# A decoder layer on eight cores: second FFN product with rows on partitions, next norm inside the first, output projection in single blocks

## The diff under test

- `wout`: each block of rows goes through its chain by itself, in the order that `wout_order` gives (M: product, first norm and residual; N: second norm; T: transpose; U: the first two up tiles on the first 256 rows, after blocks 0 and 1). The sum of the two halves' squares is made on ScalarE. The normed rows go to a tile of their own, `h2T`, and no longer to `hT`.
- `up`: the first two tiles go over the rows that are left. The next pass's `norm` runs a block at a time behind up tiles 3 to 6.
- `down`: rows lie on partitions and 512 output columns are streamed, in two halves, each over four weight tiles of 1024 inputs by 512 columns. No transposes follow. The last norm reads the product from PSUM, and DVE makes the output in place in `X1`, from where it is stored.
- The input rows for the residual of blocks 2 and up have buffers of their own (`xin`), loaded once the convolution's matmuls are done. `X1` shares memory with tiles of the next pass, so the next pass's elementwise stage waits for the last two stores.

```diff
+    def wout_order(p):
+        for step in ("M0", "M1", "N0", "M2", "N1", "T0", "M3", "T1", "N2") + (("M4",) if p == 0 else ()) + ("U0", "T2", "N3", "U1", "T3") + (("N4", "T4") if p == 0 else ()):
+            yield step[0], int(step[1])
+    def up_segs(p, i):
+        return [(0, 256), (256, 512)] + segs(p)[1:] if i < UPH else segs(p)      # UPH = 2
+    NORM_AT = {3: 0, 4: 1, 5: 2, 6: 3}
...
# PE
         def wout(p):
-            for b0 in range(0, nblk(p), 2):
-                pair = [b for b in (b0, b0 + 1) if b < nblk(p)]
...
+            for step, b in wout_order(p):
+                r = rows(b)
+                if step == "M":
+                    for hf in range(2):
                         q.wait_ge(*wready("wout", p, hf))
...
+                elif step == "T":
                     q.wait_ge(*on("dve.h2", p, b))
...
+                elif step == "U":
+                    q.wait_ge(*on("act.h2T", p, 1))
+                    up_part(p, b, [0])
+
+        def up_part(p, i, parts):
+            q.wait_ge(*wready("up", p, i))
+            w, sg = wt("up", p, i), up_segs(p, i)
+            for oc in range(4):
+                for si in parts:
+                    c0, c1 = sg[si]
+                    k = bank(ALL, ("up", p, i, oc, si), ("dve.aT", p, i, oc, si))
+                    for kc in range(KC):
+                        m = P.matmul(psb[k][:, 0:c1 - c0], lhsT=w[:, kc, oc * 128:(oc + 1) * 128], rhs=h2T[:, kc, c0:c1], start=(kc == 0), stop=(kc == KC - 1))
+                    m.then_inc(*done("pe.mm", "up", p, i, oc, si))
 
         def up(p):
...
             for i in range(8):
-                tile("up", p, i, range(4), hT, segs(p), lambda oc, si: [("dve.aT", p, i, oc, si)])
+                n = len(up_segs(p, i))
+                up_part(p, i, range(1, n) if i < UPH else range(n))
+                if p + 1 < NPASS and i in NORM_AT:
+                    norm_block(p + 1, NORM_AT[i])
 
         def down(p):
-            for i in range(8):
-                tile("down", p, i, [0], aT, segs(p), lambda oc, si: [("act.fT", p, i, si)], nk=32)
-
-        def fout(p):
...
+            for hf in range(2):
+                ks = [bank(ALL, ("down", p, b, hf), ("dve.ft", p, b, hf)) for b in range(nblk(p))]
+                for fg in range(4):
+                    q.wait_ge(*wready("down", p, hf * 4 + fg))
+                    w = wt("down", p, hf * 4 + fg)
+                    for b in range(nblk(p)):
+                        r = rows(b)
+                        for f in range(8):
...
+                            m = P.matmul(psb[ks[b]][0:r, :], lhsT=aT[:, fg * 8 + f, b * 128:b * 128 + r], rhs=w[:, f, :], start=(fg == 0 and f == 0), stop=(fg == 3 and f == 7))
...
# DVE
+        def down(p):
             q.wait_ge(*on("dma.gain1", 3, p))
+            for hf in range(2):
+                cols = slice(hf * 512, (hf + 1) * 512)
+                for b in range(nblk(p)):
+                    r, so = rows(b), 30 + 4 * b
+                    q.wait_ge(*on("act.row:fsq", p, b, hf))
+                    V.tensor_tensor(out=jk[b][0:r, cols], in0=psb[BANK[("down", p, b, hf)]][0:r, :], in1=gain[1][0:r, cols], op=ALU.mult).then_inc(*done("dve.ft", p, b, hf))
+                    if hf == 1:
+                        rstd(r, st[0:r, so + 3:so + 4], ("f", p, b))
+                        q.wait_ge(*on("dve.ft", p, b, 1))
+                        V.scalar_tensor_tensor(out=X1[0:r, b, :], in0=jk[b][0:r, :], scalar=st[0:r, so + 3:so + 4], in1=X1[0:r, b, :], op0=ALU.mult, op1=ALU.add).then_inc(*done("dve.y", p, b))
...
         def elem(p):
+            if p > 0:
+                for b in range(nblk(p - 1) - 2, nblk(p - 1)):
+                    q.wait_ge(*on(f"dma.y{b % 2}", p - 1, b))
...
# POOL (the loads of up tiles 1 to 7 and of down stand behind these adds, before and after)
-                  "down": lambda i: w_dn.rearrange("(f p) n -> p f n", p=128)[:, :, i * 128:(i + 1) * 128]}
+                  "down": lambda i: w_dn.rearrange("(f p) n -> p f n", p=128)[:, (i % 4) * 8:(i % 4) * 8 + 8, (i // 4) * 512:(i // 4 + 1) * 512]}
...
-                G.tensor_tensor(out=X1[0:r, b, :], in0=xs[xi][0:r, :], in1=jk[b % 2][0:r, :], op=ALU.add).then_inc(*done("pool.X1", p, b))
+                G.tensor_tensor(out=X1[0:r, b, :], in0=xin[b][0:r, :], in1=jk[b][0:r, :], op=ALU.add).then_inc(*done("pool.X1", p, b))
...
-                G.tensor_tensor(out=xs[xi][0:r, :], in0=X1[0:r, b, :], in1=jk[b % 2][0:r, :], op=ALU.add).then_inc(*done("pool.y", p, b))
```

More of the change, by code:

```diff
@@ L304, in emit @@
     arena[0] = 0
+    take(1152, BF16)
     X1 = t3(5, D, F32)
-    jk = [junk, take(D, F32)]
-    hbs = [hb, take(D, BF16)]
+    hbs = [take(D, BF16) for _ in range(4)]
+    assert arena[0] <= u40
+    arena[0] = u40
+    xin = [xs[0], xs[1]] + [take(D, F32) for _ in range(3)]
+    assert arena[0] <= u41
+    arena[0] = u41
+    jk = [take(D, F32) for _ in range(5)]
     aT = t3(32, 576, BF16)
-    fT = t3(KC, 576, F32)
-    rtmp = take(576, F32)
+    h2T = t3(KC, 576, BF16)
+    rtmp = [take(576, F32) for _ in range(2)]
     h8 = lambda t: t.rearrange("p (h v) -> p h v", h=8)
@@ L323, in wt @@
         flat = wball[:, (h % 6) * 2048:(h % 6 + n) * 2048]
-        return flat.rearrange("p (k c) -> p k c", c={"down": 128, "proj": 256}.get(stage, 512))
+        return flat.rearrange("p (k c) -> p k c", c={"proj": 256}.get(stage, 512))
     def wready(stage, p, i):
@@ L361, in wkv_order, with down_done @@
             if r: yield "RY", t - 2, 0
+    UPH = 2
+    def wout_order(p):
[4 more added lines that the diff above has]
+    NORM_AT = {3: 0, 4: 1, 5: 2, 6: 3}
     BANK = {}
+    def down_done(p, b, hf):
+        return on("pe.mm:down", p, b, hf) if b + 1 < nblk(p) else on("pe.mm", "down", p, hf * 4 + 3, 0, len(segs(p)) - 1)
     def pe_program():
@@ L639, in outproj, with norm_block, norm_first @@
                 tile(out, p, i, range(4), rhs, segs(p), lambda oc, si: [("dve.gated", out, p, i, oc, si)])
[L641 to L654, removed]
+        def norm_block(p, b):
+            r = rows(b)
+            q.wait_ge(*on("dve.hb", p, b))
+            k = bank(ALL, ("norm", p, b), ("act.hT", p, b))
+            for kc in range(KC):
+                m = P.transpose(out=bfv(k)[:, kc * 128: kc * 128 + r], in_=hb[0:r, kc * 128:(kc + 1) * 128], identity=identb[0:r, 0:r])
+            m.then_inc(*done("pe.hbT", p, b))
+        def norm_first():
+            for b in range(nblk(0)):
+                norm_block(0, b)
+            q.wait_ge(*on("dve.hbs"))
+            k = bank(ALL, ("norms",), ("act.hTs",))
+            for kc in range(KC):
+                m = P.transpose(out=bfv(k)[:, kc * 128: kc * 128 + 16], in_=hb[0:16, kc * 128:(kc + 1) * 128], identity=identb[0:16, 0:16])
+            m.then_inc(*done("pe.hbsT"))
         def glu(p):
@@ L713, in wout @@
         def wout(p):
-            for b0 in range(0, nblk(p), 2):
-                pair = [b for b in (b0, b0 + 1) if b < nblk(p)]
-                for hf in range(2):
-                    for s, b in enumerate(pair):
-                        r = rows(b)
+            for step, b in wout_order(p):
+                r = rows(b)
+                if step == "M":
+                    for hf in range(2):
                         q.wait_ge(*wready("wout", p, hf))
-                        k = bank(SID[s], ("wout", p, b, hf), ("dve.wres", p, b, hf))
+                        k = bank(ALL, ("wout", p, b, hf), ("dve.wres", p, b, hf))
                         for kc in range(KC):
@@ L745, in fout @@
-        def fout(p):
[L746 to L754, removed]
+            for hf in range(2):
[4 more added lines that the diff above has]
+                    for b in range(nblk(p)):
+                        r = rows(b)
+                        for f in range(8):
+                            if hf == 0 and b == 0:
+                                for si in range(len(up_segs(p, (fg * 8 + f) // 4))):
+                                    q.wait_ge(*on("dve.aT", p, (fg * 8 + f) // 4, f % 4, si))
+                            m = P.matmul(psb[ks[b]][0:r, :], lhsT=aT[:, fg * 8 + f, b * 128:b * 128 + r], rhs=w[:, f, :], start=(fg == 0 and f == 0), stop=(fg == 3 and f == 7))
+                        if fg == 3 and b + 1 < nblk(p):
+                            m.then_inc(*done("pe.mm:down", p, b, hf))
+                    m.then_inc(*done("pe.mm", "down", p, hf * 4 + fg, 0, len(segs(p)) - 1))
@@ L756, in pe_program @@
         q.wait_ge(*on("dve.const", 1))
-        norm(0)
+        norm_first()
         for p in range(NPASS):
@@ L929, in groupnorm, with rms @@
                 A.activation(out=yrs[s][:, 0:n], in_=yrs[s][:, 0:n], func=AF.Exp, scale=-0.5).then_inc(*done("act.grs", p, kc))
[L931 to L936, removed]
-                if b > 0:
[L938 to L944, removed]
+        def rms(r, total, second, out, ready, key):
+            q.wait_ge(*on(*ready))
+            if second is not None:
```

(160 more changed lines are left out.)

106 lines of the change are left out of this document (23 added, 83 removed).

## What the kernel has to compute

```python
def block(x):
    h = rms_norm(x, pre_mix_g)
    P = h @ w_in                       # 7424 columns
    A = conformer_conv_branch(P)       # GLU, convolution, LayerNorm, @ w_conv_out
    B = rwkv_branch(P)                 # recurrence over rows, group norm, @ w_rwkv_out
    m = (sigmoid(gA) * A + sigmoid(gB) * B) @ w_out
    x = x + rms_norm(m, post_mix_g)
    f = square(relu(rms_norm(x, pre_ffn_g) @ w_ff_up)) @ w_ff_down
    return x + rms_norm(f, post_ffn_g)
```

## Where the time went without the edit

| | us |
|---|---|
| median of 3 runs | 2598.61 |
| profiled execution, its own time | 2594.16 |
| its span (slowest core) | 2592.8 |
| PE busy with matmuls | 1781.8 (69%) |
| VectorE (DVE) busy | 1099.8 (42%) |
| ScalarE (ACT) busy | 956.8 (37%) |
| GpSimd (POOL) busy | 545.4 (21%) |
| DMA queue of the weight loads, share of 16 engines | 47.1% |
| chain that ended last: PE / DVE / issue / DMA / ACT | 49% / 15% / 15% / 9% / 8% |

### Profiler output for the unedited kernel

One profiled execution on the slowest core, in us unless ns is written; L12 is line 12 of the kernel. 1 busy time (PEld: TensorE's weight loads), 2 busy tenths in 40 slices (PEclk: granted clock), 3 DMA queues, 4 the chain that ended last, 5 costly groups with the idle time before them and its releaser, 6 DMA issues.

```text
span 2592.8 us, 57720 instructions; the slowest of 8 cores (2580.2 to 2592.8 us)
## 1 busy us (share of the span) xinstructions
PE 1781.8 (69%) x23125; PEld 990.7 (38%) x23264; DVE 1099.8 (42%) x1760; ACT 956.8 (37%) x1928; POOL 545.4 (21%) x536
## 2 busy tenths in 40 slices
PE   2746548964886566795866756695776756697596
PEld 1336534532443155342333246242333336343242
DVE  1775334342303954442311964433321775524221
ACT  3535433322315444332323545322321645422321
POOL 1331311031113411112112321103113221112112
PEclk9879768987998888797888878698888979699798
DMA  8240246744995330544999330274799530193597
GB/s 143 34 65 5 44 107 95 152 65 89 143 90 118 49 52 4 86 79 81 156 107 149 52 51 5 36 130 81 127 108 124 73 51 5 39 158 61 82 136 96
DMA packets 333940, 215.66 MB, mean 83 GB/s; under 512 B 170544, under 2 KB 324272, under 8 KB 333647
## 3 DMA queue, kind: packets, MB, share of 16 engines
q0 software_dynamic: 278064, 154.61, 47.1%
q1 hardware_dynamic: 55615, 57.35, 7.6%
HBM read 341.87 MB, written 15.27 MB: 138 GB/s over the span
## 4 chain that ended last, share of the span: by engine, by line
PE 49%; DVE 15%; issue 15%; DMA 9%; ACT 8%; POOL 2%; DVEq 0%; another core or an unknown queue 0%; SPq 0%; ACTq 0%; POOLq 0%
PE ps L395 28%; PE ps L474 4%; PE ps L696 4%; DMA wball<-w_dn 3%; PE ps L723 2%; DMA wball<-w_up 2%; PE ps L445 2%; DMA wball<-w_out 2%; DVE SH L1131 1%; PE ps L458 1%; DVE SH L1094 1%; DMA xs<-x_p 1%; ACT SH L794 1%; POOL SH L1552 1%; DVE SH L1145 1%
## 5 line engine op out<-in xcount | busy, mean ns | idle before, releaser
L395 PE MATMUL ps<-hT,wball 128*128 128x512 bf16 (+2 forms) x3522 | 696.0, 357 | 72.1 <-DVE junk L1380 20.3
L395 PEld LDWEIGHTS ps<-hT,wball 128*128 128x128 bf16 x3600 | 315.7, 101 | 443.8 <-issue 138.6
L395 PE MATMUL ps<-SH,wball 128*128 128x512 bf16 (+1 forms) x1883 | 363.6, 353 | 45.1 <-ACT SH L1001 23.3
L395 PEld LDWEIGHTS ps<-SH,wball 128*128 128x128 bf16 x1920 | 165.4, 100 | 241.8 <-issue 76.0
L474 PE MATMUL ps<-SH 64*64 64x64 bf16 x7200 | 162.6, 202 | 91.4 <-issue 81.0
L474 PEld LDWEIGHTS ps<-SH 64*64 64x64 bf16 x7200 | 147.5, 118 | 99.0 <-issue 97.8
L1188 DVE TENSOR_TENSOR SH<-ps,SH 128x512 bf16<-128x512 f32 x161 | 107.6, 689 | 170.2 <-PE ps L474 169.0
L1364 DVE TENSOR_TENSOR SH<-ps,SH 128x512 bf16<-128x512 f32 (+1 forms) x160 | 92.7, 596 | 169.3 <-ACT SH L1037 169.3
L1037 ACT ACTIVATE SH<-ps 128x512 f32<-128x512 f32 (+1 forms) x160 | 80.1, 521 | 170.1 <-PE ps L395 168.9
L1372 DVE TENSOR_TENSOR st<-st 128x1 f32<-128x1 f32 (+1 forms) x17 | 3.4, 201 | 304.2 <-ACT junk L1056 300.8
L868 ACT CAST SH<-ps 128x512 bf16<-128x512 f32 x161 | 96.7, 601 | 96.7 <-PE ps L474 96.6
(11 more groups left out here) (241 smaller groups left out, 2951.6 us busy)
## 6 DMA issues: line engine op xcount, KB each, us to landing
wball<-w_in POOLq DMA_DIRECT2D x32, 1024.0 KB, 11.7
wball<-w_up POOLq DMA_DIRECT2D x32, 1024.0 KB, 12.5
wball<-w_dn POOLq DMA_DIRECT2D x32, 1024.0 KB, 13.9
wball<-w_in POOLq DMA_DIRECT2D x52, 512.0 KB, 9.3
xs<-x_p SPq DMA_DIRECT2D x32, 512.0 KB, 7.5
SH<-SH SPq DMA_DIRECT2D x64, 135.5 KB, 3.7
gain<-gains SPq DMA_DIRECT2D x16, 512.0 KB, 7.5
wball<-w_ro POOLq DMA_DIRECT2D x8, 1024.0 KB, 10.7
```

What stands on the lines that cost most here:

```text
L395: m = P.matmul(psb[bs[si]][:, 0:c1 - c0], lhsT=w[:, k, oc * 128:(oc + 1) * 128], rhs=rhs[:, k, c0:c1], start=(k == 0), stop=(k == nk - 1))
```

## Forecast, written ahead of the run

The prediction took four FFN stretches to be limited by chains of short steps and 1 MB weight loads. Savings of 36, 42 and 52 us made 130, less 20, giving 2490 us, range 2450 to 2540.

## Measured

The kernel now needs 7.3% less time.

The changed kernel takes 2413.14 us (median of 4 runs, 2406.82 to 2436.41) against 2611.79 us (median of 4) of the kernel before in the same comparison: a ratio of 0.9274, 95% interval 0.9169 to 0.9379, so it is faster by 7.3%, about 190 us. The forecast was 2490 us with 2450 as its lower end: right in direction, and short by some 80 us of gain.

What follows compares the result with a forecast made beforehand.

Steps and rivals of the forecast that it cites:

- Output projection and half-row tiles: Output projection to up: singly chained blocks let two up tiles start on half the rows; 9 us per pass, 36 saved.
- The norm: Next norm between up and down, holding PE 22.6 us: 14 us saved in each of three passes, 42 in all.
- The end of a pass: After the last down product: 16 us saved at the end, estimated 12 at each of three pass boundaries, 52.
- 20 us taken off: Deduction of 20 us: 64-row block in pass 0, elementwise work waiting for stores, weights giving part back.
- The slower end: Whole FFN paced by weight stream, gains return as waits, some 8 us per pass added: about 2630 us; chance slower 0.03.

## Afterwards

### Why the prediction was short

The direction was right for the reason given: serial chains around the FFN's products left TensorE idle, and the change takes them off its path. The main cause of the measured outcome is two such chains. The down product with rows on partitions, put alone into the kernel before, gave 93 us of about 190 (ratio 0.9643): no copy, transposes and second residual pass stand behind it, so a pass ends 7.1 to 9.8 us after its last matmul and no longer 24.2 to 30.7, which makes 71 us of the 177.5 between the two profiled executions. The norm of the next pass inside the up product gave 60 to 66: put back as a stage of its own, it cost the changed kernel that much.

The forecast of 110 us was a sum of 36, 42 and 52, less 20. In the traces these terms came out at 32, 59 and 71, and in place of the 20 taken off 13 were gained; 2 more come from a short wait ahead of the last down product.

- **Output projection and half-row tiles, forecast 36 us.** The amount came out at 32 (26.5 us less from the first output matmul to the last up matmul, and 5.4 us of the norm's transposes that now stand inside it), but the mechanism was wrong, and the amount was luck. The forecast let two up tiles end earlier because half of them was done before. The steps it timed were exact (load of the second tile at 26 us, its start at 39; measured 26.4 and 38.8), but it let what the first two tiles gained stand to the end of the up product. The tiles after them are loaded only as places in the ring come free, and their landing took the lead back: TensorE waited 54.4 us in all for up's weights, and 3.4 us in the kernel without half-row tiles, which ran as fast, 2404.96 and 2411.33 us. What gained was the order of single blocks: with whole tiles, going back to pairs made the profiled span 32 us longer.
- **The norm, forecast 42 us.** Mechanism right, term too small: the gap of 64.8 us less 5.4 us of transposes leaves 59 in the traces, and putting the norm back cost 60 to 66. The forecast took off 4 to 5 us a pass for weight waits that the norm's 22.6 us were hiding, and 4 us for its transposes. The down product showed no such waits and up at most 9 us in all, and eight transposes in the stream of up matmuls take 0.45 us where they took 1.01 in the gap.
- **The end of a pass, forecast 52 us.** The last one was right (16 forecast, 17.1 measured). At the three boundaries 12 us each were estimated, without a working; the stretch from the last down matmul to the next pass's small products fell by 20.9, 16.8 and 16.1 us. Before, the whole chain of the blocks' copies, norms and adds stood ahead of the next pass's first products, 25.7 us between passes 2 and 3; after, one block's norm is left there, 9.5 us.
- **20 us taken off, for weights that give the gains back, a fifth block and store waits.** This is the step that failed most: 33 us, with the sign wrong. The forecast read the 12 us by which the last pass's 16 FFN tiles exceeded their matmuls as a sign that weights would take gains back. But the waits among them were mostly the down product's own (6.2 us for w_dn, 1.1 for w_up), and the change removed them: the down product gained 20.1 us in the trace, even though its fifth block cost 6.4 more in pass 0, as the forecast feared. The diff showed why and the forecast did not price it: the new shape of the product also loads w_dn in 512-column pieces, a tile lands in 10.2 us and not 13.9, and down no longer waits at all. With the old 128-column pieces put back the tiles took 15.6 us, down 64.5 to 67.4 us a pass, and the whole kernel 29 us more. The store waits, in the same sum, cost nothing that the trace shows: the next pass's elementwise stage began on DVE 8 to 10 us after the last store had landed, each time behind ScalarE's copy of its input. The stretch up to the next output projection did grow by 3.9 and 3.7 us in passes 1 and 2; the cause of that is open.
- **The slower end, 2630 us if the weights pace the whole FFN.** It did not happen: even with the old pieces of w_dn the kernel took 0.9385 of the time before.

In the traces the output projection's 32 us divide into 33 gained by the order of single blocks, 20 lost again by the half-row start, and 19 that stay when both are taken out. What stays open is where these 19 come from: the input rows' own buffers, the squares summed on ScalarE and the tile for the normed rows were not tried by themselves.

### What to carry to other kernels

When weights come through a ring, price each stage's waits by the tile's landing time against the matmuls of the tiles that lie between: here, with three places and 7.1 us of matmuls a tile, the down product waited at a median landing of 13.9 and of 15.6 us and did not at 10.2. Look at how long the pieces are that a new tile shape reads: the pieces alone were worth 29 of the 190 us, and the layout had been changed for another reason. An early start is worth nothing if the loads of the tiles behind it do not come earlier as well. When two parts of a change are taken out, compare kernels that differ in one of them: what one part costs can hide what the other brings. Where an engine is idle between two dense stages, inserting the small stage into one of them a block at a time won the whole gap here, less only the inserted work at its faster rate.

### What the runs showed of the hardware that was not expected

- A 1 MB weight tile in pieces of 128 columns (512 bytes read, 256 written as bf16) landed in 13.9 to 15.6 us, in pieces of 512 columns in 10.2 us, with the same bytes in 98,304 fewer packets. The page counts 170,544 packets under 512 bytes in the first case and 39,472 in the second. The Trainium skill, "DMA: Bandwidth & Descriptors", section Specifications, puts the least transfer for line rate at 512 bytes; the traces agree if it is the size written after the cast that counts. No run here separates the size read from the size written.
- A norm of 7.68 us on DVE and 8.72 us on ACT held TensorE for 22.6 us, in which its granted clock was 0.60, between the two levels of 1.2 and 2.4 GHz; eight transposes took 1.01 us there, and 0.45 us amid the up matmuls. Down products without any wait had a granted clock of 0.96 to 0.98 behind such a gap (norm put back) and of 1.00 behind up without one. A gap is not the only thing that lowers it: with the down part alone, the last down product followed 57 us of matmuls without a pause, and its granted clock was 0.85 all the same (0.86 on the neighbouring core in that stretch, 0.96 to 1.00 on the other six).
- Stores of the output, 512 KB each, from the place where it is made landed in a median of 7.1 us (2.7 before). At the three boundaries between passes, where the next pass's weights are loaded, they took 6.1 to 8.9 us; behind the last pass, where no loads follow, the same stores took 2.6 to 2.9. So it is not the place that makes them longer.
